# A two-block sequence model on one core: how the delta rule's triangles are inverted, who turns its tiles, and the order of some waits

### Which function is being tuned?

```python
lower = jnp.where(strict, jnp.einsum('bhnid,bhnjd->bhnij', k_beta, kc) * decay, 0.0)
a_mat = lower + jnp.eye(CHUNK, dtype=jnp.float32)
u = lax.linalg.triangular_solve(a_mat, v_beta, left_side=True, lower=True, unit_diagonal=True)
w = lax.linalg.triangular_solve(a_mat, k_beta * jnp.exp(g_cum)[..., None], left_side=True, lower=True, unit_diagonal=True)
qk = jnp.where(causal, jnp.einsum('bhnid,bhnjd->bhnij', qc, kc) * decay, 0.0)
...
def step(state, inp):
    u_i, w_i, qk_i, q_i, k_i, gl_i = inp
    v_new = u_i - jnp.einsum('bhcd,bhdv->bhcv', w_i, state)
    out = jnp.einsum('bhcd,bhdv->bhcv', q_i, state) + jnp.einsum('bhij,bhjv->bhiv', qk_i, v_new)
    state = state * gl_i[..., None, None] + jnp.einsum('bhcd,bhcv->bhdv', k_i, v_new)
    return state, out
```

### Which lines change?

The squares of 8 x 8 on the diagonal are inverted by forward substitution on VectorE: they are cut out of the triangle and summed to one compact tile, one TensorE product with a constant (`rep`) puts each square's values on all of its rows, seven steps of a multiply and a subtract follow, and the result is put back on the diagonal and transposed. The levels 2 and 4 are gone, and level 64 works on 64-column halves. VectorE instead of TensorE turns q, k (`turn_out(... steps=("q", "k"))`) and the gated branch (`gdn_turn`). Slots of the delta rule are moved accordingly. In the second layer's key units ScalarE's part of the first layer norm is moved ahead, and VectorE turns the first keys after chunk 2 of that norm. In `ret_end` the retention output is normalised in PSUM, then multiplied by the gate. Left out of the diff below: the declarations, the slots of the attention, and two more shifted slots of ScalarE.

```diff
@@ -37,7 +37,8 @@
-C_ID, C_TRI, C_LOW, C_M1, C_LV = 0, P, 2 * P, 3 * P, 4 * P
+C_ID, C_TRI, C_SAME, C_OWN, C_LV = 0, P, 2 * P, 3 * P, 4 * P
+SQ = 8
 C_FREQ = C_LV + 7 * P
@@ -52,8 +53,9 @@
     c[:, C_TRI:C_TRI + P] = row <= col
-    c[:, C_LOW:C_LOW + P] = row > col
-    c[:, C_M1:C_M1 + P] = -((row // 2 == col // 2) & (row > col)).astype(float)
+    c[:, C_SAME:C_SAME + P] = row // SQ == col // SQ
+    c[:, C_OWN:C_OWN + P // SQ] = row // SQ == np.arange(P // SQ)[None, :]
+    c[:, C_OWN + P // SQ:C_OWN + P // SQ + SQ] = row % SQ == np.arange(SQ)[None, :]
     for n, s in enumerate(LEVELS):
@@ -89,10 +91,10 @@
     ("gdn", GROUPS, [
-        ["q", "qk", "p2_0", "p4_0", "va2", "p8_0", "p16_0", "p32_0", "p64_0", "vn0", "qs"],
-        ["k", "ss", "va"] + [f"n{s}_0" for s in LEVELS[1:]] + ["o0", "o1"],
-        ["kk", "p2_1", "p4_1", "p8_1", "vb2", "p16_1", "p32_1", "p64_1", "st", "vn1", "ba"],
-        ["kn", "vb"] + [f"n{s}_1" for s in LEVELS[1:]] + ["ks", "bb"],
+        ["q", "kk", "rep", "p8_0", "va2", "p16_0", "p32_0", "p64_0", "vn0", "qs"],
+        ["k", "kn", "ss", "va"] + [f"n{s}_0" for s in LEVELS[3:]] + ["o0", "o1"],
+        ["qk", "p8_1", "p16_1", "vb2", "p32_1", "p64_1", "st", "vn1", "ba"],
+        ["vb"] + [f"n{s}_1" for s in LEVELS[3:]] + ["ks", "bb"],
     ]),
@@ -637,10 +642,6 @@
-            def gdn_qk(g):
-                pe.wait_ge(wide_taken, 2 * (W_GDN + 3 * g + 1))
-                turn_natural("gdn", ("q", "k"), g, n0)
-
             def gdn_keys(g):
@@ -672,20 +673,29 @@
                 mm.then_inc(done, 1)
-                pe.wait_ge(s["silu_done"], 3 * g + 2)
-                pairs("qk", g, 0)
+
+            def gdn_base(g):
+                pe.wait_ge(s["squares_placed"], g + 1)
+                dst, done = take("gdn", "rep", g)
+                pe.matmul(dst[:, :], same, pi[:, 0:COL], start=True, stop=True).then_inc(done, 1)
             def gdn_level_p(g, n):
                 size = LEVELS[n]
-                if n == 1:
+                if n == 3:
                     pe.wait_ge(s["lower_ready"], g + 1)
                 for t in range(TT):
-                    if n > 1:
+                    if n > 3:
                         in_place("gdn", f"n{size // 2}_{t}", g)
                     dst, done = take("gdn", f"p{size}_{t}", g)
                     for hh in range(4):
-                        mm = pe.matmul(dst[:, hh * P:(hh + 1) * P], head(t, lw, hh), head(t, ui, hh), start=True, stop=True)
+                        l, x = head(t, lw, hh), head(t, ui, hh)
+                        if size == 64 and hh:
+                            mm = pe.matmul(dst[0:64, hh * 64:(hh + 1) * 64], l[64:P, 0:64], x[64:P, 64:P], start=True, stop=True)
+                        elif size == 64:
+                            mm = pe.matmul(dst[:, 0:64], l, x[:, 64:P], start=True, stop=True)
+                        else:
+                            mm = pe.matmul(dst[:, hh * P:(hh + 1) * P], l, x, start=True, stop=True)
                     mm.then_inc(done, 1)
@@ -693,8 +703,8 @@
                     in_place("gdn", f"p{size}_{t}", g)
-                    if 2 <= n <= 5:
-                        pe.wait_ge(s["turned_back"], 4 * g + n - 1)
+                    if n in (4, 5):
+                        pe.wait_ge(s["turned_back"], 2 * g + n - 3)
                     dst, done = take("gdn", f"n{size}_{t}", g)
@@ -703,6 +713,13 @@
                     for hh in range(4):
+                        at = t * COL + hh * 64
+                        if size == 64 and hh:
+                            mm = pe.matmul(dst[0:64, hh * 64:(hh + 1) * 64], head(t, xi, hh)[0:64, 0:64], pi[0:64, at:at + 64], start=True, stop=True)
+                            continue
+                        if size == 64:
+                            mm = pe.matmul(dst[:, 0:64], head(t, xi, hh), pi[:, at:at + 64], start=True, stop=True)
+                            continue
                         mm = pe.matmul(to(hh * 64), head(t, xi, hh), half(head(t, pi, hh), 1), start=True, stop=True)
@@ -846,24 +863,25 @@
             def gdn_steps(g, q):
-                if q == 9:
-                    gdn_qk(g)
-                if q == 13:
+                if q == 14:
                     gdn_keys(g)
-                if q == 14:
+                if q == 15:
                     gdn_queries(g)
+                if q == 17:
+                    pe.wait_ge(s["silu_done"], 3 * g + 2)
+                    pairs("qk", g, 0)
                 if q == 18:
                     gdn_v(g)
-                if q in range(21, 33, 2):
-                    gdn_level_p(g, (q - 19) // 2)
-                if q in range(22, 33, 2):
-                    gdn_level_n(g, (q - 20) // 2)
+                if q == 19:
+                    gdn_base(g)
+                if q in (23, 25, 27, 29):
+                    gdn_level_p(g, 3 + (q - 23) // 2)
+                if q in (24, 26, 28, 30):
+                    gdn_level_n(g, 3 + (q - 24) // 2)
                 if q in (24, 26):
                     gdn_v_back(g, (q - 24) // 2)
-                if q in range(34, 39):
-                    gdn_run(g, q - 34)
-                if q == 44:
-                    branch("gdn", g, B_L1 + g)
+                if q in range(33, 38):
+                    gdn_run(g, q - 33)
@@ -1354,16 +1372,14 @@
                     act.activation(dn[:, :], dn[:, :], ACT.Exp, scale=-1.0).then_inc(s["decay_ready"], 1)
-                if n == 10:
-                    wide_out(at, pair, ACT.Copy, tiles(n0))
-                if n == 12:
+                if n == 13:
                     act.wait_ge(s["taps_ready"], g + 1)
 ...
                     first_tap(cv, 0, "q", g).then_inc(s["conv_begun"], 1)
-                if n == 14:
+                if n == 15:
                     for i, step in ((1, "k"), (0, "q")):
@@ -1399,25 +1415,25 @@
                     op.then_inc(done, 1)
+                if n == 36:
+                    copy_out("gdn", "vn0", g, vn[:, :])
                 if n == 37:
-                    copy_out("gdn", "vn0", g, vn[:, :])
-                if n == 38:
                     copy_out("gdn", "st", g, st[:, :])
                     out_squares(g, 0)
+                if n == 39:
+                    copy_out("gdn", "vn1", g, vn[:, :])
                 if n == 40:
-                    copy_out("gdn", "vn1", g, vn[:, :])
+                    out_squares(g, 1)
                 if n == 41:
-                    out_squares(g, 1)
-                if n == 42:
                     act.wait_ge(s["norms_arg"], g + 1)
                     act.activation(s_out, s_out, ACT.Sqrt).then_inc(s["out_root"], 1)
-                if n == 43:
+                if n == 42:
                     act.wait_ge(s["norms_ready"], g + 1)
 ...
                     op.then_inc(s["branch_ready"], 1)
-                if n == 47:
+                if n == 50:
                     b_parts("gdn", g, at + (3 if is_first(g) else 4), gdn_scale)
@@ -1527,10 +1543,11 @@
             chunk_mem(3)
+            layer_norm(0)
             for q in range(5, 8):
                 half(U_KV1, q)
-            kv_slots(U_KV1, W_KV1, lambda: layer_norm(0), "x1", gates_loaded, gates_hi)
+            kv_slots(U_KV1, W_KV1, lambda: None, "x1", gates_loaded, gates_hi)
@@ -1736,10 +1753,12 @@
-            def by_chunks(chunk, part=None):
+            def by_chunks(chunk, part=None, after={}):
                 for c in range(4):
                     chunk(c)
+                    if c in after:
+                        after[c]()
                     if part and c:
@@ -1781,9 +1800,9 @@
-            def turn_out(phase, g, src, rows=range(4)):
-
-                (a, na), (b, nb) = fill(phase, "ba", g), fill(phase, "bb", g)
+            def turn_out(phase, g, src, rows=range(4), steps=("ba", "bb")):
+
+                (a, na), (b, nb) = (fill(phase, step, g) for step in steps)
                 dst = banks[a // 2][:, :]
@@ -1877,19 +1896,17 @@
                 for h in range(2):
+                    b, _ = full("ret", f"o{h}", g)
+                    for t in range(TT):
+                        n, c = 2 * h + t, slice(t * SEQ, (t + 1) * SEQ)
+                        ts(b[:, c], b[:, c], small[:, 24 + 2 * n:25 + 2 * n], small[:, 40 + n:41 + n], SUB, MUL)
+                dve.drain()
+                for h in range(2):
                     b, done = full("ret", f"o{h}", g)
-                    for t in range(TT):
-                        n, c = 2 * h + t, slice(t * COL + h * SEQ, t * COL + (h + 1) * SEQ)
-                        last = stt(out=br[:, c], in0=b[:, t * SEQ:(t + 1) * SEQ], scalar=small[:, 24 + 2 * n:25 + 2 * n], in1=zs[:, c],
-                                   op0=SUB, op1=MUL)
-                    last.then_inc(done, 1)
-                dve.drain()
-                for h in range(2):
-                    for t in range(TT):
-                        n, c = 2 * h + t, slice(t * COL + h * SEQ, t * COL + (h + 1) * SEQ)
```

(116 more changed lines are left out.)

### What does the profiler show before the change?

One profiled execution on the slowest core, in us unless ns is written; L12 is line 12 of the kernel. 1 busy time (PEld: TensorE's weight loads), 2 busy tenths in 40 slices (PEclk: granted clock), 3 DMA queues, 4 the chain that ended last, 5 costly groups with the idle time before them and its releaser, 6 DMA issues.

```text
span 2935.6 us, 40528 instructions
## 1 busy us (share of the span) xinstructions
PE 2867.0 (98%) x13819; PEld 2406.5 (82%) x13819; DVE 1205.2 (41%) x2325; ACT 1364.8 (46%) x1783; POOL 2344.0 (80%) x1831
## 2 busy tenths in 40 slices
PE   9989999999979999999999999999999999999998
PEld 7878788888868888888888888788887888888886
DVE  5253343434442433334333345486535332332334
ACT  4444444444434554544546354555435444444444
POOL 8978898888877665757667588788887999999997
PEclk9999999999999999999999999999999999999999
DMA  8545555555654444434444356444554655655553
GB/s 285 190 161 182 165 191 190 180 188 178 209 180 135 144 143 134 147 122 154 140 138 145 117 172 203 157 140 153 196 164 163 200 194 188 200 186 192 197 193 132
DMA packets 284353, 502.72 MB, mean 171 GB/s; under 512 B 18021, under 2 KB 68662, under 8 KB 283190
## 3 DMA queue, kind: packets, MB, share of 16 engines
q1 hardware_dynamic: 275606, 482.55, 50.0%
q10 hardware_dynamic: 8608, 18.24, 1.7%
HBM read 498.61 MB, written 2.12 MB: 171 GB/s over the span
## 4 chain that ended last, share of the span: by engine, by line
POOL 51%; issue 25%; PE 23%; POOLq 1%; DVE 0%; DVEq 0%; ACT 0%
POOL wlo L418 51%; PE acc L474 8%; PE acc L475 8%; PE acc L476 8%; POOLq L416 0%; POOLq L413 0%; DVE x_sb L2316 0%; POOLq L418 0%; DVE big L2292 0%; DVE kv L1808 0%; DVEq L154 0%; ACT small L1427 0%; DVE small L2283 0%; POOL eps_sb L412 0%; DVE small L2309 0%
## 5 line engine op out<-in xcount | busy, mean ns | idle before, releaser
L418 POOL TENSOR_TENSOR wlo<-raw,whi 128x512 fp32r<-128x512 f32 x1824 | 2343.5, 1317 | 574.5 <-ACT whi L1050 558.2
L1050 ACT ACTIVATE whi<-raw 128x1024 fp32r<-128x1024 f32 x910 | 957.5, 1060 | 1102.6 <-PE acc L476 1058.1
L474 PE MATMUL acc<-whi,a_lo 128*128 128x512 f32 x2528 | 1002.9, 397 | 37.5 <-DVE kv L1773 19.4
L476 PE MATMUL acc<-whi,a_hi 128*128 128x512 f32 x2528 | 988.7, 391 | 0.0
L475 PE MATMUL acc<-wlo,a_hi 128*128 128x512 f32 x2528 | 987.6, 391 | 0.0
L474 PEld LDWEIGHTS acc<-whi,a_lo 128*128 128x128 f32 x2528 | 477.4, 189 | 135.7 <-DVE kv L1773 19.9
L476 PEld LDWEIGHTS acc<-whi,a_hi 128*128 128x128 f32 x2528 | 476.5, 189 | 101.0
L475 PEld LDWEIGHTS acc<-wlo,a_hi 128*128 128x128 f32 x2528 | 477.4, 189 | 95.5
L474 PE MATMUL acc<-whi,b_lo 128*128 128x512 f32 x928 | 365.6, 394 | 0.0
L476 PE MATMUL acc<-whi,b_hi 128*128 128x512 f32 x928 | 361.4, 389 | 0.0
L475 PE MATMUL acc<-wlo,b_hi 128*128 128x512 f32 x928 | 361.2, 389 | 0.0
(11 more groups left out here) (291 smaller groups left out, 2103.2 us busy)
## 6 DMA issues: line engine op xcount, KB each, us to landing
raw<-in_w_in_ret SPq DMA_DIRECT2D x176, 512.0 KB, 4.4
raw<-in_w_in_gdn SPq DMA_DIRECT2D x176, 512.0 KB, 4.3
raw<-in_w_out SPq DMA_DIRECT2D x160, 512.0 KB, 4.5
raw<-in_w_mlp_in SPq DMA_DIRECT2D x128, 512.0 KB, 4.3
raw<-in_w_mlp_out SPq DMA_DIRECT2D x128, 512.0 KB, 4.4
raw<-in_w_in SPq DMA_DIRECT2D x80, 512.0 KB, 4.6
raw<-in_w_mem_kv SPq DMA_DIRECT2D x63, 512.0 KB, 4.8
cb<-log_decays ACTq DMA_DIRECT2D x6, 512.0 KB, 5.6
```

The costliest lines, as they stand in the source:

```text
L418: part = pool.tensor_tensor(wlo[q % 4][:, c], raw_half[:, c], whi[q % 4][:, c].bitcast(f32), ALU.subtract)
L474: pe.matmul(dst, l, w_h, start=start and block == 0, stop=False)
L476: mm = pe.matmul(dst, h, w_h, start=False, stop=stop and block == KB - 1)
L1050: act.activation(whi[q % 4][:, :], raw[j][:, (q % 2) * HALF:(q % 2 + 1) * HALF], ACT.Copy).then_inc(hi_ready, 1)
```

### How fast was the old version?

| what | before |
|---|---|
| time, median of 3 | 2926.92 us |
| the profiled execution: its time, its span | 2937.41 us, 2935.6 us |
| TensorE matmul busy | 2867.0 us, 98% |
| VectorE busy | 1205.2 us, 41% |
| ScalarE busy | 1364.8 us, 46% |
| GpSimd busy | 2344.0 us, 80% |
| in 1400 to 1512 us, about one group of the delta rule: TensorE, VectorE, ScalarE, GpSimd busy | 110.43, 41.11, 58.39, 71.30 us |
| HBM | 171 GB/s over the span |

### Faster or slower?

The edit saved 1.1% of the run time.

The changed kernel takes 2894.50 us (median of 4, 2893.26 to 2899.12), the kernel before 2927.69 us beside it: a ratio of 0.989 with a 95% interval of 0.9873 to 0.9908, so 33 us faster.

A forecast was written before the change was run, and what follows sets the result against it. The prediction took TensorE, busy for 98% of the span, to bound the kernel. Its sum was 2926.9 - 53 (delta rule) - 19 (keys' wait) + 9 (new waits) = 2864 us, range 2848 to 2886.

The forecast's parts named there:

- What TensorE is relieved of: Delta rule on TensorE: level visits and turns removed, one product added; net 8.9 us a group, six groups, 53 us off.
- the added product: Delta rule on TensorE: one added 128x512 product in f32 per group, estimated at 0.5 to 1.0 us.
- The wait for the squares: Delta rule: TensorE may newly wait for VectorE's inverted 8 x 8 squares, 1 to 2 us a group, 9 us in all.
- The 14 steps: Inversion of the 8 x 8 squares on VectorE: 14 dependent steps, about 4 us by estimate from small steps of 0.17 us.
- the other end of the wait: Delta rule: TensorE reaches level 8 at about 1485 us, while the squares are inverted at about 1486 to 1488 us.
- The wait for the keys: Second layer's turned keys: TensorE's one large wait, 19.4 us; all 19 us expected back.
- The other reorderings lie where TensorE did not wait: Reorderings besides those for the second layer's keys: said to lie where TensorE did not wait; no term in the sum.

### Why was the prediction wrong?

The main cause: the substitution that VectorE got is twice as long as its operations are, because its subtractions read both operands from SBUF while GpSimd reads SBUF with short pauses only. So TensorE waits for the inverted squares in each of the six groups, 26.4 us in all, runs at half clock behind it, and loses most of what it was relieved of. With nothing changed but the products of the substitution left in PSUM, the kernel took 2864.5 us instead of 2894.5, and the wait fell to 6.7 us.

- **What TensorE is relieved of (forecast 8.9 us a group, 53 us): nearly right in five groups of six.** With the products in PSUM groups 2 to 6 took 116.0 us each, where the kernel before took 124.2: 8.2 us. That the added product cost 1.02 us, the upper end of the estimate, is in this. Group 1 got longer instead, as told below.
- **The wait for the squares (forecast 1 to 2 us a group, 9 us in all): this is the term that failed.** The 14 steps were put at 4 us by a small step that took 0.17 us. That step read two SBUF tiles as well, but it stood in a pause of GpSimd of 1.1 us, and the substitution stands beside GpSimd's work: there the 14 steps took 8.6 us, and the product behind them 2.2 instead of 1.25. The wait measured 3.9 us in groups 2 to 6 and 7.0 us in group 1. The size of this step's error is 30 us, the gain from moving the products alone. With the products in PSUM the 14 steps took 3.8 us, so the forecast had the undisturbed price right. It had the other end of the wait wrong, in the opposite direction: it let TensorE come for the squares 3.3 us behind the end of v's convolution, and TensorE came 8.9 us behind it (1203.06 against 1194.20). With 3.8 us of steps no wait was left in groups 2 to 6, where the forecast had 1 to 2 us. Chance has it that this kernel (2864.5 us) lands on the forecast time of 2864; its parts do not, since it also has the retention gain that the forecast left out, and a slower group 1.
- **What a wait costs (not in the forecast): missed.** After the waits in the delta rule the granted clock was at its lower level for 34 us in six stretches; in the kernel before it fell in none of these groups. Filling the wait with unused products took these stretches away in groups 2 to 6 and made them 6.2 us faster, though TensorE had 18 us more to do. The Trainium skill, page "TensorE: Matmul & The Clock Gate", section "What's actually happening", has TensorE at 1.2 GHz when it was idle and at 2.4 GHz when it was busy. The six stretches behind the six waits agree with that.
- **The wait for the keys (forecast 19 us back): right.** The stage is 18.4 us shorter, and TensorE no longer waits there; ScalarE's root comes at 806.07 us, six us into the stage, and the keys are turned from 826.16 on.
- **"The other reorderings lie where TensorE did not wait": wrong, to the kernel's favour.** The list of waits of the kernel before had 15.7 us for GpSimd's low parts in 4 waits, and the forecast passed over it. Two of them, 8.6 and 6.2 us, lay in the retention stage, behind a product from SBUF to SBUF on VectorE that took 13.8 us in one group and 9.3 in another. The change works on PSUM there. With the old form put back the kernel took 2904.5 us against 2894.7 on the same chip: 9.8 us, of which the trace gives 7.7 to the retention stage and some 3 to the clock in group 1 of the delta rule.

Together: the two changes outside the delta rule, put alone into the kernel before, made it 26 us faster (2903.3 beside 2929.6), and the rebuilt delta rule, which the forecast had at 44 us, brought about 9.

Open is group 1 of the delta rule, 11 to 13 us slower in the trace with 42 matmuls fewer in its stretch. TensorE waits 7.0 us for the squares there, 2.9 us for GpSimd's low parts and 1.5 us for the placed squares, none of which it did before beyond 0.2 us, and it ran at the lower clock for 10.2 us. The group has two slots of work in each eighth of its z unit, so the slots come closer together while VectorE's chain is as long; with the products in PSUM it still waits 6.7 us for the squares. Its substitution was slowed less than the others' (5.1 us for the 14 steps, as GpSimd paused for 2.6 us beside it), which speaks for the slots; that was not tried.

### What carries over to other kernels?

Before work is moved to VectorE beside a busy GpSimd, look where its operands lie: a dependent chain of small steps is priced by its slowest form, and an operand left in PSUM can be worth a factor of five on a step. When a row is taken as the price of such a step, look also at what GpSimd did at that moment: the 0.17 us that misled here were measured in one of its pauses. A slot in a fixed instruction stream that comes 4 us too early costs the wait and the lower clock behind it. And a small wait of TensorE in the list of waits for an engine with slack is a thread to pull: it led to a 14 us stall here.

### What did the hardware show that was not expected?

- A subtraction of 128x56 f32 on VectorE with both operands in SBUF took 0.9 to 1.28 us as a rule while GpSimd was subtracting from SBUF, and about 0.2 us with one operand in PSUM; one of 128x32 in a 0.8 us pause of GpSimd took 0.19 us. GpSimd's instructions take 1.3 us each, so it looks as if each such step waits for about one of them. The Trainium skill, page "SBUF — State Buffer", section "Who interferes with whom", says: "A DVE instruction with two SBUF inputs contends with a GpSimd instruction that reads SBUF". This case agrees: with one operand moved to PSUM all 42 subtractions took 0.17 to 0.21 us.
- A product from SBUF to SBUF with a scalar per partition (128x256) took 0.34 us at best and 1.34 us as a rule, but 9.3 and 13.8 us in single cases. GpSimd worked without a pause all that time. The product of 13.8 us ended 0.2 us after GpSimd's run, but the two of 9.3 us ended 2.4 us before it, so a pause of GpSimd is not needed to let them through. Whether it happens differs between executions of one kernel: of two profiled executions with the old end in the changed kernel one had it, and one had not. The Trainium skill, page "SBUF — State Buffer", section "Who interferes with whom", has it that the second of the two to issue is blocked until the first instruction finishes. By GpSimd's 1.3 us for an instruction that would allow about 1.3 us of standing still, which fits the usual case and not these; the measurement decides.
- Times of the kernel before on one chip ran from 2917.79 to 2944.14 us, wider than the changed kernel's 2892.83 to 2898.61 beside it. That these stalls are what spreads them is an inference from the single profiles.
